# The last stage of a decoder step: tiles summed on TensorE moved to VectorE, and the final scaling split between VectorE and ScalarE with GpSimd

**Profile.** The page is one execution under the profiler, slowest core; times in us unless marked ns, Lnnn a source line. Parts: engine busy times, 40 slices in busy tenths (PEclk is TensorE's granted clock), DMA queues, the critical chain, the costliest instruction groups (busy, mean ns, idle before and its releaser), DMA issues. The chain is left out here.

```text
span 2085.6 us, 27264 instructions
## 1 busy us (share of the span) xinstructions
PE 1897.1 (91%) x10890; PEld 1131.3 (54%) x10890; DVE 592.2 (28%) x1362; ACT 442.1 (21%) x930; POOL 273.8 (13%) x420
## 2 busy tenths in 40 slices
PE   7999999999999999988999995799688889888884
PEld 5644444444445665665666664456455555555551
DVE  3110000000013433334555552466512221111116
ACT  3211111100012332232444441222111011110103
POOL 1021111000000000002222210213321211111100
PEclk9999999999999999998999996899789899999997
DMA  8212210222110000006777762553679999999986
GB/s 248 81 71 72 77 72 36 72 82 77 57 48 1 1 1 1 1 1 274 280 271 282 266 237 79 234 179 111 255 297 420 420 418 417 413 404 411 396 361 253
DMA packets 91425, 400.28 MB, mean 192 GB/s; under 512 B 22656, under 2 KB 28256, under 8 KB 60544
## 3 DMA queue, kind: packets, MB, share of 16 engines
q1 hardware_dynamic: 71040, 297.50, 36.2%
q0 software_dynamic: 20160, 101.24, 12.9%
q10 hardware_dynamic: 128, 0.20, 0.0%
HBM read 372.44 MB, written 46.88 MB: 201 GB/s over the span
## 5 line engine op out<-in xcount | busy, mean ns | idle before, releaser
L790 PE MATMUL psum<-arena 128*128 128x512 f32 (+1 forms) x1280 | 526.3, 566 | 0.0
L790 PEld LDWEIGHTS psum<-arena 128*128 128x128 f32 x1280 | 239.1, 190 | 259.3 <-issue 235.0
L1196 PE MATMUL psum<-arena 128*64 128x256 f32 (+1 forms) x2048 | 284.7, 412 | 65.7 <-DMA arena<-in_w_up_dram 65.5
L1196 PEld LDWEIGHTS psum<-arena 128*64 128x64 f32 (+1 forms) x2048 | 205.0, 155 | 135.7 <-issue 83.4
L1803 DVE COPY arena<-psum 128x512 f32<-128x512 f32 (+5 forms) x52 | 27.8, 544 | 522.0 <-PE psum L858 226.4
L1002 PEld LDWEIGHTS psum<-arena 128*128 128x128 f32 x1280 | 142.0, 142 | 29.3 <-issue 26.0
L1002 PE MATMUL psum<-arena 128*128 128x128 f32 x1280 | 153.7, 276 | 2.4 <-DVEq L1851 2.4
L1215 PE MATMUL psum<-arena 128*64 128x512 f32 (+1 forms) x512 | 131.3, 595 | 0.7 <-DVE arena L2104 0.7
L1382 ACT COPY arena<-psum 128x512 f32<-128x512 f32 x160 | 90.5, 587 | 176.3 <-PE psum L1002 176.3
L1365 ACT ACTIVATE arena<-psum 128x512 f32<-128x512 f32 (+1 forms) x72 | 40.4, 562 | 411.5 <-PE psum L790 400.8
L1859 DVE COPY arena<-psum 128x512 f32<-128x512 f32 x160 | 109.7, 691 | 36.2 <-PE psum L1002 33.5
(11 more groups left out here) (301 smaller groups left out, 1953.4 us busy)
## 6 DMA issues: line engine op xcount, KB each, us to landing
arena<-in_w_gate_dram SPq DMA_DIRECT2D x64, 1024.0 KB, 11.9
arena<-in_w_up_dram SPq DMA_DIRECT2D x64, 1024.0 KB, 20.6
arena<-in_w_down_dram SPq DMA_DIRECT2D x64, 1024.0 KB, 21.9
arena<-in_w_in_dram SPq DMA_DIRECT2D x8, 2048.0 KB, 7.9
z_act<-arena SPq DMA_DIRECT2D x64, 256.0 KB
arena<-z_act SPq DMA_DIRECT2D x8, 2048.0 KB, 10.0
arena<-in_x_prompt_dram SPq DMA_DIRECT2D x16, 512.0 KB, 4.6
arena<-y_rows SPq DMA_DIRECT2D x8, 1024.0 KB, 9.9
```

The costliest lines, as they stand in the source:

```text
L790: last = mm(out[:, 0:w], xn_t[:, k, t * P:t * P + P], w_blk[n % 2][:, k, 0:w], start=(k == 0), stop=(k == KD - 1))
L1196: last = mm(bank(2 + u)[rows, DE * x:DE * x + DE], xg_t[u][:, k, rows], w_e[slot][x][:, k, :], start=(k == 0), stop=(k == KD - 1))
```

**Old kernel.**

| quantity | before |
|---|---|
| time, median of 3 runs | 2089.73 us (2087.42 to 2094.85) |
| the profiled execution: its own time | 2087.42 us |
| the profiled execution: span of the records | 2085.6 us |
| last stage, from `moe_end` (2047.5) to the end of the span | 38.1 us |
| busy in the span: PE / DVE / ACT / POOL | 1897.1 / 592.2 / 442.1 / 273.8 us |

**Task.**

```python
def rmsnorm(x, g):
    y = x * lax.rsqrt(jnp.mean(x * x, axis=-1, keepdims=True) + EPS)
    return y * g

def grouped_expert_ffn(xt, expert, weights, w_gate, w_up, w_down):
    ...
    out = ys[pos] * w_sorted[:, None]               # one row for each (token, choice)
    return jnp.zeros_like(xt).at[tok_sorted].add(out)

    ...
    xp = x + grouped_expert_ffn(...)                # channel_mixer: residual + two weighted expert rows
y_prompt = rmsnorm(xp, norm_f_g)
y_sample = rmsnorm(xs, norm_f_g)
```

**Modification.** TensorE has no work in the last stage any more, and the diagonal matrices are gone: VectorE sums all nine tiles. The final scaling of tile t - 1 (not t - 2) follows the sums of tile t on VectorE. For the tiles 0, 2, 4, 6 and 8 it is the same operation as before. For the tiles 1, 3, 5 and 7 VectorE takes only the reciprocal; ScalarE multiplies the row by it, behind the root of the next tile, and GpSimd multiplies the result by the gain. The order of the stores stays.

```diff
@@ -62,7 +62,6 @@
 CAPR = (TOK + BLK - 1) // BLK * BLK
 NBLK = NE * CAPR // P
 PAD = 1e6
-PE_TILES = (2, 4, 6)
 CAP_STEPS = (TOK + BLK - 1) // BLK - 1
 QB = 2 * H * P
 
@@ -417,7 +416,6 @@
         fin = [x[:, 0:D] for x in y2]
         junk8 = take(D, o)
         stat8 = [take(2, o) for _ in range(NT)]
-        diag = {t: [take(P, o) for _ in range(2)] for t in PE_TILES}
         assert o[0] <= attn_base + 4 * 6144
 
 
@@ -483,8 +481,8 @@
         marks = sem("marks")
         moe_end = sem("experts_done")
         f_in = [sem(f"y_rows_in{i}") for i in range(4)]
-        f_sum, f_rs, f_ok = sem("f_summed"), sem("f_rstd"), sem("f_ready")
-        f_inv = sem("f_inv")
+        f_sum, f_rs, f_ok, f_okp = sem("f_summed"), sem("f_rstd"), sem("f_ready"), sem("f_ready_odd")
+        f_inv, f_sc = sem("f_inv"), sem("f_scaled")
         f_st = sem("out_stored")
 
         xp = x_prompt.rearrange("b s d -> (b s) d")
@@ -542,12 +540,6 @@
                 return [(dst[:, c, 2 * n + x], src[:, x, c]) for x in range(2) for c in range(2)]
             src = out[0:DR, 0:H * RS].rearrange("p (h b t) -> p h b t", h=H, b=NB)
             return [(qsr[half, :].rearrange("p (b h t) -> p h b t", b=NB, h=H), src) for half in (slice(0, DR), slice(DR, P))]
-
-        def row_sum(t):
-
-            if t in PE_TILES:
-                return bank(2 * PE_TILES.index(t), 2)
-            return fin[t][0:rows_of(t), :]
 
         def stage_end(eng, k):
 
@@ -726,7 +718,10 @@
 
 
             def out_rows(sp, t):
-                sp.wait_ge(f_ok, t + 1)
+                if t % 2 == 0:
+                    sp.wait_ge(f_ok, t // 2 + 1)
+                else:
+                    sp.wait_ge(f_okp, t // 2 + 1)
                 sp.dma_start(yp[t * P:(t + 1) * P, :] if t < NTP else ys, fin[t][0:rows_of(t), :]).then_inc(f_st, 16)
 
             sp.wait_ge(moe_end, 1)
@@ -1240,18 +1235,6 @@
                         down(NST + j, extra)
 
 
-            pe.wait_ge(moe_end, 1)
-            pe.wait_ge(r_dve, NT + 3)
-            for k, t in enumerate(PE_TILES):
-                pe.wait_ge(f_in[t % 4], 16 * (t // 4 + 1))
-                for half in range(2):
-                    cols = slice(512 * half, 512 * half + 512)
-                    mm(bank(2 * k + half), ident, x2[:, t, cols], start=True, stop=False)
-                    mm(bank(2 * k + half), diag[t][0], y2[t][:, cols], start=False, stop=False)
-                    last = mm(bank(2 * k + half), diag[t][1], y2[t][:, D + 512 * half:D + 512 * half + 512], start=False, stop=True)
-                last.then_inc(r_pe, 1)
-
-
         @block.scalar
         def _(act):
             A = nc.scalar.activation
@@ -1504,14 +1487,17 @@
             A(d_exp, d_sub, ACT.Exp).then_inc(r_exp, 1)
             a_step = Count(act, act_c)
 
+            def scale_odd(n):
+                act.wait_ge(f_inv, n + 1)
+                A(fin[n][0:rows_of(n), :], fin[n][0:rows_of(n), :], ACT.Copy, scale=stat8[n][0:rows_of(n), 1:2]).then_inc(f_sc, 1)
+
             for n in range(NT):
                 r = rows_of(n)
-                if n in PE_TILES:
-                    act.wait_ge(r_pe, NT + 4 + PE_TILES.index(n))
-                else:
-                    act.wait_ge(f_sum, sum(t not in PE_TILES for t in range(n)) + 1)
-                a_step(A(junk8[0:r, :], row_sum(n), ACT.Square, scale=D ** -0.5, accum_out=stat8[n][0:r, 0:1]))
+                act.wait_ge(f_sum, n + 1)
+                a_step(A(junk8[0:r, :], fin[n][0:r, :], ACT.Square, scale=D ** -0.5, accum_out=stat8[n][0:r, 0:1]))
                 A(stat8[n][0:r, 0:1], stat8[n][0:r, 0:1], ACT.Sqrt, bias=eps[0:r]).then_inc(f_rs, 1)
+                if n >= 1 and n % 2 == 0:
+                    scale_odd(n - 1)
 
 
         @block.gpsimd
@@ -1712,6 +1698,12 @@
                         rows_out(0, NST + j, NST, 2 * NST + 4 * j + 3)
                         scattered(0, j + yo_used + 1)
             pool.sem_inc(moe_end, 1)
+
+
+            for t in range(1, NT, 2):
+                pool.wait_ge(f_sc, t // 2 + 1)
+                G.tensor_tensor(fin[t], fin[t], gf, ALU.mult).then_inc(f_okp, 1)
+
 
 
         @block.vector
@@ -2138,28 +2130,22 @@
             step(tt(g_den, g_den, d_sub, ALU.mult))
             step(V.reciprocal(gates[:, :, 0], g_den))
             step(tt(gates[:, :, 1], gates[:, :, 0], d_exp, ALU.mult))
-            dve.wait_ge(moe_end, 1)
-            for t in PE_TILES:
-                for c in range(2):
-                    last = ts(diag[t][c], ident, gates[:, t, c:c + 1], None, ALU.mult)
-            last.then_inc(r_dve, 1)
 
             def last_scale(t):
                 r = rows_of(t)
                 dve.wait_ge(f_rs, t + 1)
                 V.reciprocal(stat8[t][0:r, 1:2], stat8[t][0:r, 0:1]).then_inc(f_inv, 1)
-                dve.wait_ge(f_inv, t + 1)
-                stt(fin[t][0:r, :], row_sum(t), stat8[t][0:r, 1:2], gf[0:r, :], ALU.mult, ALU.mult).then_inc(f_ok, 1)
+                if t % 2 == 0:
+                    dve.wait_ge(f_inv, t + 1)
+                    stt(fin[t][0:r, :], fin[t][0:r, :], stat8[t][0:r, 1:2], gf[0:r, :], ALU.mult, ALU.mult).then_inc(f_ok, 1)
 
             for t in range(NT):
                 r = rows_of(t)
-                if t not in PE_TILES:
-                    dve.wait_ge(f_in[t % 4], 16 * (t // 4 + 1))
-                    step(stt(fin[t][0:r, :], y2[t][0:r, 0:D], gates[0:r, t, 0:1], x2[0:r, t, :], ALU.mult, ALU.add))
-                    stt(fin[t][0:r, :], y2[t][0:r, D:2 * D], gates[0:r, t, 1:2], fin[t][0:r, :], ALU.mult, ALU.add).then_inc(f_sum, 1)
-                if t >= 2:
-                    last_scale(t - 2)
-            last_scale(NT - 2)
+                dve.wait_ge(f_in[t % 4], 16 * (t // 4 + 1))
+                step(stt(fin[t][0:r, :], y2[t][0:r, 0:D], gates[0:r, t, 0:1], x2[0:r, t, :], ALU.mult, ALU.add))
+                stt(fin[t][0:r, :], y2[t][0:r, D:2 * D], gates[0:r, t, 1:2], fin[t][0:r, :], ALU.mult, ALU.add).then_inc(f_sum, 1)
+                if t >= 1:
+                    last_scale(t - 1)
             last_scale(NT - 1)
```

**Forecast.** VectorE was taken to bound the last 38 us: its last sum two microseconds later, then a longer tail and 3.5 us of stores, moving the end 4.3 us. Predicted 2094.0 us, between 2089.5 and 2098.5.

**Effect.** The edit cost 0.58% of the run time.

| quantity | before | after |
|---|---|---|
| time, median of 8 runs | 2089.50 us (2085.01 to 2094.85) | 2099.84 us (2097.56 to 2105.81) |
| ratio after / before, 95% interval | | 1.0058 (1.0046 to 1.0072) |
| the profiled execution: its own time, its span | 2087.42, 2085.6 us | 2100.13, 2098.3 us |
| last stage, first load issued to the end of the span | 38.0 us | 52.1 us |
| first sum on VectorE to the end of the span | 33.2 us | 47.0 us |

The kernel became slower by 0.58%, about 12 us. The ratio is taken over more executions than the two medians above, which lie 10.3 us apart (25 executions of the changed kernel have a median of 2100.77 us). The whole of the loss lies in the last stage: in the two profiled executions the first load of that stage is issued at 2047.57 and at 2046.22, and from there the changed kernel needs 14.1 us more.

The account below looks back on a forecast made before the run.

Parts of the forecast that it names:

- VectorE's sums without TensorE: Last stage: VectorE gains six sums, loses four scalings; its last sum ends near 2081.2 instead of 2079.05.
- A scaling on VectorE: Last stage: a scaling with the reciprocals of two tiles costs VectorE 1.57 us.
- The scalings ahead of the last sum: Last stage, VectorE: these scalings take about 6.1 us beside the tiles' sums.
- the forecast 22.7 for the sums: Last stage, VectorE: nine tiles of sums at 2.52 us each take 22.7 us.
- The rival named: Last stage: GpSimd's products and VectorE's sums stretch each other, about 1 us per product, 2098 us; slower had chance 0.25.
- The way behind the last sum: Tile 7's tail: square and root 1.5 us, ScalarE's pass 1.06, GpSimd's product 2.35, ending near 2086.4 with hand-overs.
- The end of the span: Final stores: 512 KB and 32 rows take 3.5 us instead of 2.4, ending the span at about 2090.
- The sum that was written: Last stage: the end moves from 2085.6 to about 2090, 4.3 us or 0.2% later.

**Why the prediction was wrong.**

The kernel became slower by 0.58% (1.0046 to 1.0072), to 2099.84 us; the prediction was 2094.0 us, at most 2098.5, with +4.3 us in the last stage, and called it no clear difference. The main cause of the loss: the split of the scaling brings GpSimd's products beside VectorE's operations, where each of three holds one VectorE scaling for 2.1 us, and it gives GpSimd the last operation, whose closing drain of 6.4 us then ends the span. Those two are 6.3 and 3.1 of the 13.8 us that the stretch from the first sum to the end grew (33.2 to 47.0 us); the other 4.4 are what was forecast. With the sums alone moved to VectorE and no split, the kernel took 2090.29 us, a ratio of 1.0006 (0.9990 to 1.0023).

- **VectorE's sums without TensorE, said to end two microseconds later: right in size.** Two sums of a tile were priced at 2.52 us and the scalings at their old length. From the first to the last sum the changed kernel takes 35.13 us instead of 26.69; without the 6.3 us of the three held scalings this is 2.2 us more.
- **A scaling on VectorE, taken at its old length of 1.28 us, or 1.57 us with its reciprocals: the step that failed.** The scalings ahead of the last sum were put at about 6.1 us (four times 1.57 is 6.3); of the 35.13 us to the end of the last sum, 12.4 are left for them when the forecast 22.7 for the sums are taken off. Three of VectorE's five took 3.37 us each. Each had begun just after a product of GpSimd and ended 1.08 us behind it, so for the length of the product it had hardly moved. With the gain read from PSUM those scalings fell to 1.28 us, and the following sum, which reads two tiles of SBUF, rose from 1.27 to 2.19. With a separate copy of the gain for GpSimd they stayed at 3.0 to 3.1 us, ending 1.08 us behind products that took 1.99 us there. So the cause is a second SBUF operand on VectorE while GpSimd's product is at work in SBUF, and not the shared gain tile or VectorE as a whole; whether the product's reads or its write hold VectorE, no run separates. The Trainium skill, page "SBUF — State Buffer", section "Who interferes with whom", says it so: "A DVE instruction with two SBUF inputs contends with a GpSimd instruction that reads SBUF", and the one that comes second waits; by that rule these scalings wait and those with PSUM do not, and the runs agree with it (3.37 and 1.28 us).
- **The rival named, that the two engines stretch each other by about a microsecond in each of four products, to 2098 us: the right pair, the wrong shape.** Almost nothing is shared out; one of the two waits for the other. VectorE waited 2.09 us, three times; and at the last product, where VectorE was first by 0.9 us, GpSimd took 2.58 us instead of 2.35. It named VectorE's sums where its scalings were held, was priced too low (6.3 us were lost on VectorE, not 4) and was held for a side case.
- **It could be read before.** In the kernel before, GpSimd's other product of this size (L1612) meets a VectorE scaling (L1926) in an earlier stage, as its timeline there shows:

```profile
1326.95 2.35 POOL L1612 TENSOR_TENSOR arena<-arena 128x1024 f32<-128x1024 f32 x1 [15.79 <-DMA arena<-z_act]
...
1328.62 1.77 DVE L1926 SCALAR_TENSOR_TENSOR arena<-arena 128x1024 f32<-128x1024 f32 x1
...
1444.61 1.23 DVE L1939 TENSOR_TENSOR arena<-arena 128x1024 f32<-128x1024 f32 x1
1444.91 3.12 POOL L1612 TENSOR_TENSOR arena<-arena 32x1024 f32<-32x1024 f32 x1 [7.25 <-DMA arena<-z_act]
```

  The scaling takes 1.77 us there, at its shortest 1.285, and ends 1.08 us behind the product, exactly as in the last stage. And the one product that found VectorE at work on two tiles of SBUF (at 1444.91, with 32 rows of the same length) took 3.12 us instead of 2.35. The forecast took 2.35 us for the product from that line and did not look at what stood beside it.
- **The way behind the last sum, said to be 1.5 us of square and root, 1.06 us of ScalarE's pass, 2.35 us of product and hand-overs: right in its steps, and to the hundredth by luck.** 5.2 us were forecast from the last sum's end to the product's end, and 5.20 us measured (2086.42 to 2091.62). But the product took 2.58 us, held as said above, and the pass 1.13, and the 0.3 us allowed for hand-overs were not needed. From there to the end of the stores 3.5 us were estimated, and the last landing came 3.2 us later.
- **The end of the span, taken as the end of the stores: the second step that failed.** The span ends when the last engine has closed. GpSimd's closing drain ended 6.44 us behind its product and 3.3 us behind the last landing. With tile 7 scaled on VectorE, so that GpSimd ends earlier, the gap between the last landing and the end fell from 3.49 to 0.40 us; with an operation of 0.10 us added late on GpSimd to the kernel before, it was 4.81 us instead of 0.40.

The sum that was written, +4.3 us, with 6.3 us for the holds and 3.1 us for the drain added, is 13.7 us; the stretch grew by 13.8 us in the two profiled executions, and the runs by 12.1 us (9.6 to 15.0, both by the ratio).

**What to carry to other kernels.**

Work handed to an idle GpSimd is not free for VectorE: list which of VectorE's operations read two SBUF tiles in the same stretch, expect the one that comes later to wait until the other is nearly or wholly done, and look for an old place in the trace where the same two lines already met. If they must meet, an operand in PSUM takes a VectorE operation out of it, but the wait passes to the next operation that has two in SBUF. And before an engine is given the last piece of work, read how long its closing takes: here GpSimd's 6.4 us were hidden as long as it had finished long before the last store.

**What the runs showed of the hardware that was not expected.**

- GpSimd's closing drain ends 6.42 to 6.44 us behind its last work, in every kernel here: 6.42 us where it had only signalled the end of the experts, 6.43 us after a memset of 0.10 us, 6.44 us after products. VectorE's last drains took 1.31 us and ended 0.05 us behind its last operation.
- GpSimd's product of 128x1024 took 2.35 us with the gain in its old place and 1.99 us with a copy of it elsewhere in SBUF, the other operand being the same. Why is open; no run here tells.
- A held VectorE operation of this kind (one that takes 1.28 us alone) ends 1.08 to 1.09 us behind GpSimd's product, however long it was held. A held product, which takes 2.35 us alone, ends 2.20 us behind the VectorE operation that was first: 2.58 us at the end of the changed kernel, 3.12 us in the earlier stage of the kernel before.
